# Output projection, cross-attention and the norms around them as one software pipeline in an encoder layer

**Profile.** The page is one execution under the profiler, slowest core; times in us unless marked ns, Lnnn a source line. Parts: engine busy times, 40 slices in busy tenths (PEclk is TensorE's granted clock), DMA queues, the critical chain, the costliest instruction groups (busy, mean ns, idle before and its releaser), DMA issues.

```text
span 1764.4 us, 24347 instructions; the slowest of 8 cores (1751.9 to 1764.4 us)
## 1 busy us (share of the span) xinstructions
PE 1325.5 (75%) x8195; PEld 674.7 (38%) x8195; DVE 548.6 (31%) x904; ACT 685.5 (39%) x1280; POOL 542.3 (31%) x433
## 2 busy tenths in 40 slices
PE   1248767678657659988739349887599999799997
PEld 1123331123223338876614224333344444344443
DVE  2453110001110148888714611343512111111111
ACT  3310035546655439988713611543511111111111
POOL 0013245543221238899816100035000012100012
PEclk9999785569787869999969579999599999899999
DMA  7300230000100000000044360353144411344301
GB/s 168 126 0 7 37 48 0 1 1 8 17 1 0 1 10 3 2 2 3 2 108 143 61 116 16 48 91 65 36 72 74 82 31 53 73 82 73 60 36 60
DMA packets 37812, 80.25 MB, mean 45 GB/s; under 512 B 5018, under 2 KB 20646, under 8 KB 37566
## 3 DMA queue, kind: packets, MB, share of 16 engines
q0 software_dynamic: 26928, 46.44, 16.7%
q1 hardware_dynamic: 10766, 32.27, 5.5%
HBM read 116.54 MB, written 8.59 MB: 71 GB/s over the span
## 4 chain that ended last, share of the span: by engine, by line
PE 59%; ACT 11%; DMA 9%; issue 7%; POOL 6%; DVE 6%; SPq 0%; ACTq 0%; POOLq 0%; DVEq 0%
PE pb L654 17%; PE pb L669 15%; PE pb L462 4%; PE pb L731 4%; PE pb L587 3%; PE pb L741 3%; DMA arena<-x 2%; ACT arena L360 2%; PE pb L475 2%; ACT arena L951 2%; PE pb L851 2%; DMA arena<-w_gu 2%; DVE arena L380 1%; DMA arena<-w_out 1%; POOL arena L1499 1%
## 5 line engine op out<-in xcount | busy, mean ns | idle before, releaser
L654 PE MATMUL pb<-arena 128*128 128x512 bf16 x1408 | 309.7, 383 | 23.9 <-DMA arena<-w_gu 23.7
L669 PE MATMUL pb<-arena 128*128 128x512 bf16 x1216 | 268.1, 384 | 28.2 <-DMA arena<-w_out 21.9
L654 PEld LDWEIGHTS pb<-arena 128*128 128x128 bf16 x1408 | 138.1, 99 | 195.2 <-issue 34.4
L669 PEld LDWEIGHTS pb<-arena 128*128 128x128 bf16 x1216 | 119.8, 99 | 176.2 <-issue 36.6
L424 POOL TENSOR_TENSOR arena<-arena 128x1024 f32<-128x1024 f32 x48 | 112.6, 2347 | 227.1 <-DVE arena L420 227.1
L1312 DVE TENSOR_TENSOR arena<-pb,arena 128x512 bf16<-128x512 f32 x88 | 56.8, 686 | 277.1 <-ACT arena L1038 276.9
L1038 ACT ACTIVATE arena<-pb 128x512 bf16<-128x512 f32 x88 | 47.8, 594 | 244.9 <-PE pb L654 244.8
L395 PE MATMUL pb<-arena 128*128 128x128 bf16 x400 | 50.6, 306 | 117.7 <-DVE arena L380 117.7
L410 ACT ACTIVATE arena<-pb 128x1024 f32<-128x1024 f32 x48 | 49.2, 1024 | 227.6 <-PE pb L669 227.6
L1108 ACT CAST arena<-pb 128x512 bf16<-128x512 f32 x224 | 124.4, 602 | 15.5 <-PE pb L855 12.0
L1482 POOL DMA_DIRECT2D arena<-w_gu x44 | 23.4, 532 | 313.3 <-PE pb L654 277.6
(11 more groups left out here) (197 smaller groups left out, 2125.2 us busy)
## 6 DMA issues: line engine op xcount, KB each, us to landing
arena<-w_gu POOLq DMA_DIRECT2D x44, 512.0 KB, 5.5
arena<-x SPq DMA_DIRECT2D x32, 512.0 KB, 3.6
out<-arena SPq DMA_DIRECT2D x16, 512.0 KB, 2.6
arena<-w_inr POOLq DMA_DIRECT2D x6, 1024.0 KB, 15.0
arena<-w_dn POOLq DMA_DIRECT2D x3, 1536.0 KB, 25.4
arena<-w_ckv POOLq DMA_DIRECT2D x4, 1024.0 KB, 11.8
arena<-w_cq POOLq DMA_DIRECT2D x2, 1024.0 KB, 10.2
arena<-w_co POOLq DMA_DIRECT2D x2, 1024.0 KB, 12.1
```

The lines of the kernel that those rows point to most:

```text
L654: ins = pe.matmul(out=bank(B + 2 * a_ + nn), lhsT=w_[:, c, a_, :], rhs=h3T[:, c, CS[tg * 2 + nn]], start=c == 0, stop=c == 7)
L669: ins = pe.matmul(out=p2[:, CS[hf]], lhsT=lhs(c), rhs=w_[:, c, CS[hf]], start=c == 0, stop=c == nk - 1)
```

**Timings so far.**

| | us |
|---|---|
| median of 3 runs | 1766.46 (1765.51 to 1768.03) |
| the profiled execution: its own time | 1765.93 |
| its span on the slowest core | 1764.4 |
| PE busy in the span | 1325.5 (75%) |
| ACT, DVE, POOL busy | 685.5, 548.6, 542.3 |
| mean granted clock, core 0 | 0.88 |

**Task.**

```python
def _rms_norm(x, gain):
    y = x * lax.rsqrt(jnp.mean(x * x, axis=-1, keepdims=True) + EPS)
    return y * gain

def _memory_cross_attention(h, mem_n, w_q, w_kv, w_o):
    q = (h @ w_q).reshape(b, s, 4, 256)
    kv = mem_n @ w_kv
    k, v = kv[..., :D], kv[..., D:]                  # each as (b, m, 4, 256)
    p = softmax(einsum('bqhd,bkhd->bhqk', q, k) * 256 ** -0.5, axis=-1)
    return einsum('bhqk,bkhd->bqhd', p, v).reshape(b, s, D) @ w_o

def reference(...):
    ...                                              # proj = rms_norm(x) @ w_in, split
    mix = concatenate([attn_o, dn_o], axis=-1) @ w_out
    x = x + _rms_norm(mix, g_mix_post)
    c = _memory_cross_attention(_rms_norm(x, g_cross_pre), _rms_norm(mem, g_mem), w_cq, w_ckv, w_co)
    x = x + _rms_norm(c, g_cross_post)
    gu = _rms_norm(x, g_ffn_pre) @ w_gate_up
    x = x + _rms_norm((silu(gu[..., :D_FF]) * gu[..., D_FF:]) @ w_down, g_ffn_post)
```

**Modification.** The phases from `oproj` to `norm_d` become one phase `mid` of 30 beats. In beat g, for each stream whose index lies in 0 to 15: output projection of tile g; post-norm, residual and cross norm of tile g-1; a unit of queries (g-5), each 512 tokens of one head; its scores (g-7); its softmax and values (g-8); the second projection with post-norm and residual of tile g-12; ffn transposes of tile g-13. Scores now have the tokens on the partitions, the maximum is subtracted, and P is scaled and transposed by PE. The keys and values of the memory move to a phase `mem` behind `proj`. `w_out` and `w_cq` are asked for in the last beats of `dn`, `w_co`, `w_dn` and the first two tiles of `w_gu` within `mid`. mixT serves in turn as mixer output, normed input, attention output and ffn input. In `dn`, Dx, D2 and eg have one buffer instead of two, kqg three instead of four, and eg and kqg are made four beats later. Square roots in `mid` are taken by Ln and Exp on ACT.

```diff
-        PHASES = (..., "proj", "attn", "conv", "dnp", "dn", "oproj", "norm_b", "norm_c", "cproj", "cross", "co", "norm_d", "ffn")
+        PHASES = (..., "proj", "mem", "attn", "conv", "dnp", "dn", "mid", "ffn")
...
+        MB = 30
+        def on(g, off):
+            return 0 <= g - off < 16
...
+        def pe_mid(pe):
+            def tbank(kind, i):
+                n = TNO[(kind, i)]
+                if n:
+                    pe.wait_ge(m_te, n)
+            for g in range(MB):
+                if on(g, 12):
+                    c_ = g - 12
+                    if c_ == 0:
+                        pe.wait_ge(d_wco, 32)
+                    pe.wait_ge(m_oc, 4 * (c_ // 4) + 4)
+                    if c_:
+                        pe.wait_ge(m_s2, c_)
+                    for c in range(8):
+                        for hf in range(2):
+                            ins = pe.matmul(out=bank(2 + hf), lhsT=mixT[:, c, TS[c_]], rhs=wco[:, c, CS[hf]], start=c == 0, stop=c == 7)
+                    ins.then_inc(m_c, 1)
+                if on(g, 13):
+                    t = g - 13
+                    pe.wait_ge(m_h2, t + 1)
+                    tbank("t3", t)
+                    for c in range(8):
+                        ins = pe.transpose(out=bankb(7)[:, c, :], in_=hb2[t % 2][:, TS[c]], identity=identb)
+                    ins.then_inc(m_t3, 1)
+                if on(g, 5):
+                    u = g - 5
+                    if u == 0:
+                        pe.wait_ge(d_wcq, 16)
+                    pe.wait_ge(m_te, TNO[("t2", 4 * (u // 4) + 3)] + 1)
+                    if u:
+                        pe.wait_ge(m_qv, u)
+                    mid_q(pe, u, 0)
+                if on(g, 8):
+                    u = g - 8
+                    pe.wait_ge(m_pn, u + 1)
+                    tbank("tp", u)
+                    for mt in range(2):
+                        for i in range(4):
+                            ins = pe.transpose(out=bankb(7)[:, 4 * mt + i, :], in_=Pb[u % 2][:, i, TS[mt]], identity=identb)
+                    ins.then_inc(m_tp, 1)
+                if on(g, 5):
+                    u = g - 5
+                    pe.wait_ge(m_qa, u + 1)
+                    mid_q(pe, u, 1)
+                if on(g, 8):
+                    u = g - 8
+                    pe.wait_ge(m_te, TNO[("tp", u)] + 1)
+                    for dc in range(2):
+                        for mt in range(2):
+                            ins = pe.matmul(out=bank(4 + dc), lhsT=vc[:, mt, TS[2 * (u % 4) + dc]], rhs=PTb[u % 2][:, mt, :], start=mt == 0, stop=mt == 1)
+                    ins.then_inc(m_v, 1)
+                if on(g, 0):
+                    if g == 0:
+                        pe.wait_ge(d_wo, 48)
+                    else:
+                        pe.wait_ge(m_s1, g)
+                    for c in range(8):
+                        for hf in range(2):
+                            ins = pe.matmul(out=bank(hf), lhsT=mixT[:, c, TS[g]], rhs=wo[:, c, CS[hf]], start=c == 0, stop=c == 7)
+                    ins.then_inc(m_o, 1)
+                if on(g, 7):
+                    u = g - 7
+                    pe.wait_ge(m_qa, u + 1)
+                    pe.wait_ge(m_qv, u + 1)
+                    if u:
+                        pe.wait_ge(m_oc, u)
+                    for i in range(4):
+                        for dc in range(2):
+                            ins = pe.matmul(out=pbig[2][:, 256 * i:256 * i + 256], lhsT=qcb[u % 4][:, dc, TS[i]], rhs=kcT[:, 2 * (u % 4) + dc, :], start=dc == 0, stop=dc == 1)
+                    ins.then_inc(m_s, 1)
+                if on(g, 1):
+                    t = g - 1
+                    pe.wait_ge(m_h1, t + 1)
+                    tbank("t2", t)
+                    for c in range(8):
+                        ins = pe.transpose(out=bankb(7)[:, c, :], in_=hb1[t % 2][:, TS[c]], identity=identb)
+                    ins.then_inc(m_t2, 1)
+            pe.wait_ge(m_t3, 16)
+            pe.sem_inc(ph["pe"], 1)
+        def act_rms(act, src, col, s_, n):
+            act.activation(out=mjunk, in_=src, func=AF.Square, accum_out=small[:, col:col + 1]).then_inc(s_, 1)
+            act.wait_ge(s_, 3 * n + 1)
+            act.activation(out=small[:, col + 1:col + 2], in_=small[:, col:col + 1], func=AF.Ln, scale=1.0 / D, bias=EPS).then_inc(s_, 1)
+            act.wait_ge(s_, 3 * n + 2)
+            act.activation(out=small[:, col + 1:col + 2], in_=small[:, col + 1:col + 2], func=AF.Exp, scale=-0.5).then_inc(s_, 1)
+        def act_mid(act):
+            for g in range(MB):
+                if on(g, 1):
+                    t = g - 1
+                    act.wait_ge(m_o, t + 1)
+                    act_rms(act, pbig[0][:], 2 * (t % 4), m_a1, t)
+                if on(g, 8):
+                    u = g - 8
+                    mx, nb = small[:, 32 + 4 * (u % 2):36 + 4 * (u % 2)], small[:, 40 + 4 * (u % 2):44 + 4 * (u % 2)]
+                    act.wait_ge(m_mx, u + 1)
+                    act.mul(out=nb, in_=mx, mul=-1.0 / 16).then_inc(m_nb, 1)
+                    act.wait_ge(m_nb, u + 1)
+                    if u >= 2:
+                        act.wait_ge(m_tp, u - 1)
+                    for i in range(4):
+                        ins = act.activation(out=Pb[u % 2][:, i, :], in_=pbig[2][:, 256 * i:256 * i + 256], func=AF.Exp, scale=1.0 / 16, bias=small[:, 40 + 4 * (u % 2) + i:41 + 4 * (u % 2) + i], accum_out=small[:, 48 + 4 * (u % 2) + i:49 + 4 * (u % 2) + i])
+                    ins.then_inc(m_p, 1)
+                if on(g, 12):
+                    t = g - 12
+                    act.wait_ge(m_c, t + 1)
+                    act_rms(act, pbig[1][:], 16 + 2 * (t % 4), m_a2, t)
+                if on(g, 5):
+                    u = g - 5
+                    act.wait_ge(m_q, 2 * u + 1)
+                    if u >= 4:
+                        act.wait_ge(m_s, u - 3)
+                    act.copy(out=qcb[u % 4][:, 0, :], in_=bank(6)).then_inc(m_qa, 1)
+                if on(g, 1):
+                    t = g - 1
+                    act.wait_ge(m_x1, t + 1)
+                    act_rms(act, x1[:, t, :], 8 + 2 * (t % 4), m_n1, t)
+                if on(g, 8):
+                    u = g - 8
+                    act.wait_ge(m_v, u + 1)
+                    act.wait_ge(m_q, 8 * (u // 4) + 8)
+                    act.copy(out=mixT[:, 2 * (u % 4):2 * (u % 4) + 2, CS[u // 4]], in_=pbig[2][:].rearrange("p (a n) -> p a n", a=2)).then_inc(m_oc, 1)
+                if on(g, 12):
+                    t = g - 12
+                    act.wait_ge(m_x2, t + 1)
+                    act_rms(act, x1[:, t, :], 24 + 2 * (t % 4), m_n2, t)
+            act.wait_ge(m_oc, 16)
+            act.sem_inc(ph["act"], 1)
 
...
+            begin(pool, "mid")
+            wdv = w_dn.rearrange("(c p) n -> p c n", p=128)
+            for g in range(MB):
+                if on(g, 1):
+                    t = g - 1
+                    pool.wait_ge(d_r[t % 4], 16 * (t // 4 + 1))
+                    pool.wait_ge(m_s1, t + 1)
+                    pool.tensor_tensor(out=x1[:, t, :], in0=etmp, in1=x1[:, t, :], op=ALU.add).then_inc(m_x1, 1)
+                if on(g, 12):
+                    t = g - 12
+                    pool.wait_ge(m_s2, t + 1)
+                    pool.tensor_tensor(out=x1[:, t, :], in0=etmp2, in1=x1[:, t, :], op=ALU.add).then_inc(m_x2, 1)
...
+                if n:
+                    act.wait_ge(e_qk, n)
+                    act.wait_ge(e_d2, n)
+                act.activation(out=Dx, in_=bank(6), func=AF.Exp).then_inc(e_dx, 1)
```

More of the change, by code:

```diff
@@ L187, in build_program @@
         gdnb = A.alloc("gdnb", [128, 128], F32, top=True)
-        A.release("cosT", "sinT", "ropeA0", "ropeA1", "ropeB0", "ropeB1")
-        attn_oT = A.alloc("attn_oT", [128, 4, S_LEN], BF16, top=True)
+        kcT = A.alloc("kcT", [128, 8, 256], BF16, top=True)
+        vc = A.alloc("vc", [128, 2, D], BF16, top=True)
+        xm = [A.alloc("xm%d" % i, [128, D], F32) for i in range(2)]
+        memT = A.alloc("memT", [128, 8, 256], BF16)
+        wsm = [A.alloc("wsm%d" % i, [128, 8, 512], BF16) for i in range(2)]
+        norm_c_mem = alloc_norm("c")
+        free_norm("c")
+        A.release("xm0", "xm1", "memT", "wsm0", "wsm1", "cosT", "sinT", "ropeA0", "ropeA1", "ropeB0", "ropeB1")
+        mixT = A.alloc("mixT", [128, 8, S_LEN], BF16, top=True)
+        attn_oT, dn_oT = mixT[:, 0:4, :], mixT[:, 4:8, :]
         sk_f = A.alloc("sk_f", [1, 8], F32)
@@ L246, in build_program @@
         oy = [A.alloc("oy%d" % i, [128, 4, 128], BF16) for i in range(2)]
+        A.release("ktok", "vtok", "Ltab", "Rtab", "kgs", "gl", "gate_s", "cwt", "gdnb", "cbd", "Vb",
+                  *["%s%d" % (k_, i) for k_, n_ in (("Dx", 1), ("D2", 1), ("eg", 1), ("qkb", 4), ("Mb", 2), ("kqg", 3), ("kgb", 2), ("gib", 2), ("Rb", 2), ("Yv", 2), ("Vn", 2), ("of", 1), ("og", 1), ("oq", 1), ("oy", 2)) for i in range(n_)],
```

(98 more changed lines are left out.)

387 lines of the change are left out of this document (165 added, 222 removed).

**Predicted.** Chains of dependent work, not PE, were to set the beats: 324 us plus 15 for a low clock, 339 in place of 314. 1766 + 27 - 44 - 20 - 5 + (339 - 314) = 1749 us, range 1705 to 1805.

**Outcome.** The kernel now needs 1.4% more time.

| | before | after |
|---|---|---|
| median of the runs, us | 1766.9 | 1792.6 |
| ratio after / before, 95% interval | | 1.0145 (1.0125 to 1.0165) |
| the profiled execution's span on its slowest core | 1764.4 | 1790.3 |
| PE, DVE, ACT, POOL busy in it | 1325.5, 548.6, 685.5, 542.3 | 1346.9, 582.4, 694.1, 540.8 |

The change costs 1.45%, some 26 us. The forecast was 17 us faster; the time lies within its range, on the other side of no change. In some executions the cores of a die run slower at a lower clock, and the ratios and the times given for the experiments leave these out (with the old stages put back two of four are left).

A forecast was written before the change was run, and what follows sets the result against it.

The forecast's parts named there:

- Beats with softmax: In the middle: one bank pair serves scores and values, so the softmax steps follow each other, an estimated 12 us a beat.
- The weights w_out, asked for before the delta rule ends, free about 20 us.: At the delta rule's end: asking for w_out some beats earlier takes away about 20 of its 22.8 us on PE.
- The memory stage costs 27 us behind the input projection, for 44 us in the middle.: Behind the input projection: memory keys and values cost 27 us, not 44, their weights' second half still exposed.
- The delta rule's single buffers cost nothing.: In the delta rule: going to single buffers was counted as zero us.
- Loading the first two tiles of w_gu ahead saves 5 us.: At the FFN's start: its first two weight tiles, loaded ahead, take 5 us off the kernel.
- the 314 us that the beats replaced: Between delta rule and first gate-up matmul: the 381 us stretch less 23 and 44 us becomes the beats.
- Chains, not PE, set a beat; the middle takes 339 us.: In the beats: PE's work is about 230 us, but chains set 324 us, and a low clock adds 15: 339.
- 97 were forecast for 12 and the end: In the middle: 12 light beats of 7.7 us each, and 5 us at the end.
- 82.5 were forecast for 5: In the middle: 5 beats with all streams, about 16.5 us each, of which PE has 14.5 us.
- the 7.7 forecast: Light beat: square and root 1.7, scaling 1.3, GpSimd's add 2.35, second square and root 1.7, handoffs 0.6 us.
- A clock as in the attention stretch (0.61) shows the matmuls of light beats, 15 us.: Light beats: PE idles half, the clock drops to 0.61, single-buffered output banks expose matmuls: 15 us more.
- The forecast for slower, 1835 us: Middle: half clock and in-order engines meeting across streams give 14.5 us beats, 425 us in all; chance of slower 0.30.

**Why the prediction was wrong.**

The main cause of the outcome: the pipeline of beats takes longer than the separate stages that it replaces. With the old stages put back and all else of the change kept, the kernel took 1746.9 us (ratio 0.988 to before), and the middle, the stretch from the first matmul of the output projection to the first of the net, 305 us; as a pipeline it takes 351 us, and the kernel 1792.6. What surrounds the pipeline is a gain of 20 us, the pipeline a loss of 46.

The step that failed is the length of a beat: the forecast followed the data of one tile and ACT's order, and the ring that closes a beat goes through the orders of DVE and PE too. Beats with softmax were taken as 12 us and measured 13.0 to 16.8. The forecast had the middle 19 us shorter than before (44 us of work moved out, 25 added by the beats), and it came out 5.7 us shorter. With two costs ahead of it that were also too small, this turned the sign.

Point by point:

- *The weights w_out, asked for before the delta rule ends, free about 20 us.* Right: the gap behind the delta rule went from 20.8 to 1.2 us.
- *The memory stage costs 27 us behind the input projection, for 44 us in the middle.* Right in kind, mis-sized: the stretch there grew by 37.7 us. The norm of the memory, the load of the second half of its weights (PE idle 9.2 us for it, where it was 7.5 before) and the entry into the next stage all stand bare.
- *The delta rule's single buffers cost nothing.* Wrong: the stage took 8.4 us more; with the buffers alone it took 3.9 more. Most of the rest arises behind the start of its last unit, while w_out and w_cq load.
- *Loading the first two tiles of w_gu ahead saves 5 us.* The saving came, and was counted twice. PE's wait for the first tile, 9.2 us before, is gone, but it lay ahead of the net, within the 314 us that the beats replaced. The net itself took 1.2 us more; PE waits 0.5 us there for the first tile that is not loaded ahead.
- *Chains, not PE, set a beat; the middle takes 339 us.* The mechanism held, and the size was 12 us short: 351. The 339 were 324 for the beats and 15 for a low clock in light beats (those without softmax), so the beats were 27 us short. On core 1 the 14 light beats took 119.9 us, where 97 were forecast for 12 and the end; the 12 with softmax but not all streams 171.8 for 144; the 4 with all streams 59.5, where 82.5 were forecast for 5 (14.9 us a beat for 16.5). In a light beat 8.7 us stand for the 7.7 forecast, and the chain of waits shows what was left out; from one scaling to the next (kernel after, core 1; start us, us, what):

```profile
966.00 1.29 DVE arena L1313
...
967.44 2.35 POOL arena L1519
...
969.86 1.16 ACT arena L1020 x2
...
971.71 1.29 DVE arena L1313
...
973.25 0.62 PE pb L702 x8
...
973.96 0.63 DVE arena L1318
...
974.70 1.29 DVE arena L1313
```

  After the add and the second square and root the ring goes on over DVE's scaling for the norm, PE's transposes and DVE's copy of them, since DVE does that copy first in the next beat. The forecast had the next tile's square start as soon as ACT was free, and took no engine's order but ACT's into account.

  Nothing in the forecast stood for the first beat: it took 15.7 us on core 1, 6.4 of them because DVE waits, before its first scaling, for three gains that this scaling doesn't need (median of the cores 7.1 us, where it is 0.4 with the old stages). No run was made with that wait moved.
- *A clock as in the attention stretch (0.61) shows the matmuls of light beats, 15 us.* Not as argued: the granted clock was 0.80 in beats 1 to 4, 1.00 in beats 5 to 7 and 0.81 in the last ones, and the ring above holds no matmul of the output projection (its 16 took 5.3 us beside it). That these 15 us covered half of what the beats lacked is luck.

The three costs that were too small (11, 8 and 12 us) and the load counted twice (5 us, and 1 that the net took more) make 37 us; the forecast was some 43 us too low (1749 for 1792.6). The rest is between core medians and the slowest core, and rounding. The forecast for slower, 1835 us, had two reasons, a half clock through most light and softmax beats, and in-order engines that meet across streams. The second came in part: the beats took 351 us in all, not 425. The first was small where a run shows it: with filler matmuls that kept PE busy, the granted clock of beats 8 to 11 (queries, softmax, output projection) went from 0.82 to 1.00, and these four beats became 9 us shorter in all.

Why does the pipeline lose to the stages? Not because PE is full: it is busy 251 of 351 us, and 240 of 308 with the old stages. In the stages each kind of work runs over two to eight of the banks that PE writes, and of PE's work only the values of cross-attention wait for the copies of the unit just before. In the beats all eight banks are in use too, but each stream owns one bank or pair, and every engine takes the streams in one fixed order. Then the longest ring of waits through the banks and orders is the beat (in the softmax beats: maximum on DVE, exponentials on ACT, scaling on DVE, then PE's transposes, queries, values, output projection and scores, and the next maximum), and a wait in one stream holds all others on that engine.

Two runs show it. With values and transposes of P (the softmax's result) a beat later, the ring was cut where it was seen. From the first maximum to the last that gained 12 us, where 30 to 40 had been expected of the middle, as PE's transposes then waited 1.8 us for a bank that DVE emptied only behind the softmax, and the one beat more at the end took 10 us back: the kernel stayed at 1.0142. With ACT's and DVE's work in another order besides, the same instructions took 24 us less (1.0016), with PE 90% busy in the beats with softmax and output projection. What remains, 328 us against 305 in stages, no run took apart. The trace shows three places: the light beats at both ends, most of them at 8.6 to 10.3 us, the beats behind the output projection at 12.2, and the wait for the gains. The new form of softmax, which adds the maximum and the scaling and transposes of P, is in all the pipelined kernels and not in the old stages, so its share of the 46 us is open.

The Trainium skill, "Perfetto Trace Analysis", section "Matmul Optimizations", says to "Ensure all 8 PSUM banks are being leveraged". All eight are in use in the beats, and the stretch takes 351 us against 305; that they are in use was not enough here. No run changed how many banks a stream has.

**What to carry to other kernels.**

A pipeline over in-order engines is worth what its longest ring allows, and the ring must be followed through every engine's program order and every single buffer, not only through the data: list for each beat, engine by engine, what stands ahead of each wait. Before a well-filled sequence of stages is pipelined, compare its time with the busy time of its fullest engine: here 305 us against 240, so at most 65 us were to be had, and fill, drain and 13 to 17 us beats took more than that. Read a load in the chain of waits beside the timeline: 6.6 us of it in the net were 0.5 us of idle time on PE. And test parts apart: the early loads, the moved stage and the single buffers, kept without the pipeline, make this kernel 1.2% faster.

**What the runs showed of the hardware.**

TensorE's clock fell to its lower level, 1.2 GHz, within a beat, and rose to 2.4 GHz again within the same beat. In beat 10 of the kernel after, a beat of queries, softmax and output projection, PE had been idle for 4.9 us (waiting for the scaled softmax), and the matmuls with 512 columns behind that began 0.43 us apart, where the 16 of the output projection, begun 5 us later, began 0.22 us apart and took 3.62 us. In beat 9, after 3.6 us of idle time, the first four matmuls with 512 columns began 0.22 us apart and only the later ones 0.43. The granted clock of beats 8 to 11 was 0.82; with 16 filler matmuls in the idle time of each it was 1.00, and the beats were 2.2 us shorter, with more work on the engine. The Trainium skill, "TensorE: Matmul & The Clock Gate", section "HAM oscillation — how this bites in real kernels", tells of the same swing in a loop that waits for a transfer between bursts of matmuls. The trace agrees, with DVE and ACT as what is waited for.
